# Halo rows, mask weights, input halves, weight tiles and the spill copy at the start of a conformer layer: when each is loaded

**Trace summary.** One profiled execution on the slowest core, in us unless ns is written; L12 is line 12 of the kernel. 1 busy time (PEld: TensorE's weight loads), 2 busy tenths in 40 slices (PEclk: granted clock), 3 DMA queues, 4 the chain that ended last, 5 costly groups with the idle time before them and its releaser, 6 DMA issues.

```text
span 2968.5 us, 49012 instructions; the slowest of 8 cores (2959.5 to 2968.5 us)
## 1 busy us (share of the span) xinstructions
PE 2896.5 (98%) x17753; PEld 1380.7 (47%) x17753; DVE 1836.9 (62%) x2823; ACT 521.2 (18%) x909; POOL 418.8 (14%) x517
## 2 busy tenths in 40 slices
PE   5999999999999999999999999999999999999997
PEld 2444555455554444444444444444444444444445
DVE  2467566756647877741688852246775677665467
ACT  2111111111112121030012021121111111111233
POOL 0000100010022041110023110130001000100420
PEclk9999999999999999999999999999999999999998
DMA  8764964498378677888868889964449645965633
GB/s 198 126 130 95 162 113 86 86 156 150 75 210 165 121 135 137 152 148 154 148 119 150 150 151 209 181 162 88 92 90 158 123 86 102 161 122 131 134 69 114
DMA packets 74090, 396.19 MB, mean 133 GB/s; under 512 B 9472, under 2 KB 13824, under 8 KB 34816
## 3 DMA queue, kind: packets, MB, share of 16 engines
q0 software_dynamic: 50096, 324.82, 62.4%
q1 hardware_dynamic: 23760, 68.24, 7.3%
HBM read 625.55 MB, written 67.11 MB: 233 GB/s over the span
## 4 chain that ended last, share of the span: by engine, by line
PE 91%; DVE 3%; DMA 3%; issue 2%; ACT 0%; POOL 0%; SPq 0%; DVEq 0%; POOLq 0%; ACTq 0%
PE ps L529 35%; PE ps L599 30%; PE ps L654 12%; PE ps L789 7%; PE ps L720 4%; DMA ring<-f1u 1%; PE ps L758 1%; DMA low<-xT 1%; DMA ring<-f1g 1%; DVE h L1260 1%; DVE low L1260 1%; DVE h L1876 0%; PE ps L837 0%; DVE rs L1255 0%; DVE rs L1881 0%
## 5 line engine op out<-in xcount | busy, mean ns | idle before, releaser
L529 PE MATMUL ps<-low,ring 128*128 128x512 bf16 (+1 forms) x4032 | 764.9, 349 | 2.8 <-DVE low L1743 2.8
L529 PEld LDWEIGHTS ps<-low,ring 128*128 128x128 bf16 x4032 | 347.6, 98 | 396.5 <-issue 16.7
L599 PE MATMUL ps<-low,ring 128*128 128x512 bf16 x1920 | 418.2, 379 | 0.0
L599 PE MATMUL ps<-h,ring 128*128 128x496 bf16 x1824 | 390.2, 374 | 0.0
L1718 DVE SCALAR_TENSOR_TENSOR h<-low,dww_sb,h 128x512 f32<-128x512 bf16 x480 | 361.4, 818 | 0.0
L599 PEld LDWEIGHTS ps<-low,ring 128*128 128x128 bf16 x1920 | 187.9, 98 | 226.5
L599 PEld LDWEIGHTS ps<-h,ring 128*128 128x128 bf16 x1824 | 177.7, 98 | 200.5 <-issue 3.1
L529 PE MATMUL ps<-h,ring 128*128 128x496 bf16 (+2 forms) x1024 | 204.7, 356 | 14.6 <-DMA ring<-f1g 8.2
L1528 DVE SCALAR_TENSOR_TENSOR tmp<-ps,tmp 128x496 f32<-128x496 f32 (+1 forms) x128 | 84.2, 679 | 126.5 <-PE ps L654 125.0
L1968 POOL TENSOR_TENSOR rs<-rs,sq 128x512 f32<-128x512 f32 x105 | 126.3, 1203 | 198.8 <-ACT sq L950 195.3
L529 PEld LDWEIGHTS ps<-h,ring 128*128 128x128 bf16 x1024 | 101.2, 99 | 110.4 <-issue 22.7
(11 more groups left out here) (195 smaller groups left out, 3179.9 us busy)
## 6 DMA issues: line engine op xcount, KB each, us to landing
ring<-win POOLq DMA_DIRECT2D x96, 1024.0 KB, 9.3
ring<-f1g POOLq DMA_DIRECT2D x22, 1024.0 KB, 13.3
ring<-f1u POOLq DMA_DIRECT2D x22, 1024.0 KB, 10.4
ring<-f2g POOLq DMA_DIRECT2D x22, 1024.0 KB, 12.0
ring<-f2u POOLq DMA_DIRECT2D x22, 1024.0 KB, 8.6
ring<-f1d POOLq DMA_DIRECT2D x16, 1024.0 KB, 10.5
hsp<-h POOLq DMA_DIRECT2D x32, 512.0 KB, 15.2
hsp<-low POOLq DMA_DIRECT2D x32, 512.0 KB, 13.8
```

Source lines behind the costliest of these rows:

```text
L529: ins = e.matmul(out, lhs(k), rhs(k), start=(first and k == 0), stop=(k == nk - 1), skip_group_check=True)
L599: ins = e.matmul(ps[:, b, lo:], w[:, k, :], xo[:, k, lo:], start=(k == 0 and m in (4, 3, 1, 6)), stop=(k == 7), skip_group_check=True)
```

**Old kernel.**

- median of 3 runs: 2982.98 us (2977.72 to 3314.76)
- profiled execution, its time: 2970.04 us
- its span, slowest core (of 2959.5 to 2968.5): 2968.5 us
- TensorE busy: 2896.5 us, 98% of the span
- VectorE, ScalarE, GpSimd busy: 62%, 18%, 14%
- mean granted TensorE clock, core 0: 0.991
- one VectorE product, one normalised chunk, one ScalarE silu in this stage: 0.67, 0.67, 0.58 us
- halo rows on VectorE: reciprocal and 16 products: 0.35 and 2.69 us
- sums of normalised x on VectorE behind the first B pair: 6.89 us
- ScalarE's change of function table: 1.28 us
- halo statistics, 16 small matmuls: 0.55 us
- last packets of the halo rows; first tile packet: 21.5; 23.3 us
- packets of 2 KB of x's second half and more, 57.8 to 64 us: 796
- DMA engines empty between x's second half and g2: 64.0 to 66.8 us

**Computes.**

```python
h = h + 0.5 * swiglu(rmsnorm(h, ffn1_norm), w_gate, w_up, w_down)   # f1: 2048 -> 5632 -> 2048
n = rmsnorm(h, mix_norm)
z = n @ w_in                       # u_a, v_a, glu_a, glu_b, gate_a, gate_b, 2048 columns each
y_a = spatial_gating(u_a, v_a, ...) @ w_a_proj      # 128x128 masks over positions, 8 groups
y_b = conformer_conv(glu_a, glu_b, dw_w, ...) @ w_b_proj   # causal depthwise, width 31
m = sigmoid(gate_a) * y_a + sigmoid(gate_b) * y_b
h = h + m @ w_out
h = h + 0.5 * swiglu(rmsnorm(h, ffn2_norm), ...)    # f2, same shape as f1
h = h + sigmoid(rmsnorm(h, ple_norm) @ w_ple_gate) * (p @ w_ple_proj)
out = rmsnorm(h, final_norm)
```

**Modification.**

- The load of the mask weights moves in GpSimd's queue from the head to behind the issue of the sixth tile (t == 5, u2); its memset on VectorE moves behind the sums that follow the first B pair.
- The halo rows move in SyncE's queue from behind x's half A to behind half B and a wait for g2; with them ScalarE's square moves behind the silu of block 5 of A, TensorE's statistics behind the first gate unit of B, the root behind that unit's silu, and VectorE's normalisation behind the product of block 0 of B.
- SyncE's wait ahead of x's half B is for u0 instead of g1.
- GpSimd's wait ahead of g2 is for x's second quarter of B instead of the last.
- VectorE's wait for x's half B moves from ahead of the first product to ahead of the normalisation of B.
- Each pair of copies to `hsp` waits for product 1 of a Strassen pair of its own (j = 3 to 6).

```diff
--- before.py
+++ after.py
@@ -683,7 +683,7 @@
                                 stat(s, B)
                             if x == A and s == "f1" and kind == "up" and f == 3:
                                 stat_x(B)
-                            if s == "f1" and x == A and f == 0 and kind == "gate":
+                            if s == "f1" and x == B and f == 0 and kind == "gate":
                                 stat_h(s)
                 js = pairs(s, i)
                 if halo and i == 0:
@@ -1060,6 +1060,11 @@
                         continue
                     for fl in range(2):
                         silu(s, x, 2 * j + fl)
+                        if s == "f1" and x == A and 2 * j + fl == 5:
+                            e.wait_ge(xh_ld, 16)
+                            square_h(s)
+                        if s == "f1" and x == B and 2 * j + fl == 0:
+                            std_h(s)
                         if s == "f1" and x == A and f_in(2 * j + fl):
                             lo, hi = f_in(2 * j + fl)
                             for dc in range(lo, hi):
@@ -1238,9 +1243,6 @@
                 e.wait_ge(x_ld[A][dc // 4], 16)
             square("f1", A, dc)
         std("f1", A)
-        e.wait_ge(xh_ld, 16)
-        square_h("f1")
-        std_h("f1")
         ffn("f1", "mix")
         mix(0)
         mix(1)
@@ -1589,16 +1591,23 @@
                             else:
                                 xns(s, vi, B, 5 * f - 5, 5 * f)
                         product(s, x, f)
+                        if x == B and s == "f1" and f == 0:
+                            xn_h(s, vi)
                         if x == A and s == "f2" and f == 3:
                             xns(s, vi, B, 15, 16)
                         if x == A and s == "f1" and f == 3:
                             recip(s, B)
+                            for q in range(4):
+                                e.wait_ge(x_ld[B][q], 16)
                             xns(s, vi, B, 0, 10)
                         if x == A and s == "f1" and f == 4:
                             xns(s, vi, B, 10, 16)
                             edge(s, B)
                     if x == B and j == 0:
                         x_sums(s)
+                        if halo:
+                            e.wait_ge(wm_ld, 16)
+                            e.memset(wmT[64:128, :, 0:64], 0.0).then_inc(wm_masked, 1)
                     if x == B and j == LEAD[s] - 1:
                         if s == "f2":
                             e.wait_ge(h_sp[B][3], 32)
@@ -1914,18 +1923,13 @@
         e.memset(onesD[:, :], 1.0 / D).then_inc(consts_ok, 1)
         e.memset(ident[:, :], 1.0).then_inc(consts_ok, 1)
         e.memset(onesF[:, :], 1.0 / D).then_inc(consts_ok, 1)
-        e.wait_ge(wm_ld, 16)
-        e.memset(wmT[64:128, :, 0:64], 0.0).then_inc(wm_masked, 1)
         e.wait_ge(vecs_ld, 16)
         e.wait_ge(ident_ok, 1)
         for q in range(4):
             e.wait_ge(x_ld[A][q], 16)
         recip("f1", A)
         xns("f1", V_F1, A, 0, NDC)
-        xn_h("f1", V_F1)
         edge("f1", A)
-        for q in range(4):
-            e.wait_ge(x_ld[B][q], 16)
         ffn("f1", V_F1, "mix", V_MIX)
         mix(0)
         mix(1)
@@ -1935,7 +1939,6 @@
 
 
     def pool_prog(e):
-        e.dma_start(out=wmT[:, :, :], in_=wsT_d.rearrange("p (g i) -> p g i", i=128)).then_inc(wm_ld, 16)
         p_start = before.index(order.index(("f2e", 0)))
         down_tile = {tile_of[s, "d", n]: (s, n) for s in ("f1", "f2") for n in range(16)}
 
@@ -2040,7 +2043,7 @@
                             conv_sums(p, c)
                             summed.add((p, c))
             if t == 4:
-                e.wait_ge(x_ld[B][3], 16)
+                e.wait_ge(x_ld[B][1], 16)
             if before[t] in down_tile and down_tile[before[t]][1] % 8:
                 add_to_h(down_tile[before[t]][0], down_tile[before[t]][1] - 1)
             if t == p_start:
@@ -2058,6 +2061,8 @@
             e.dma_start(out=ring[:, place[t], 0:nk_of(t) * 256], in_=wd[name][j]).then_inc(w_ld[place[t]], 16)
             if before[t] in down_tile and down_tile[before[t]][1] % 8 == 7:
                 add_to_h(*down_tile[before[t]])
+            if t == 5:
+                e.dma_start(out=wmT[:, :, :], in_=wsT_d.rearrange("p (g i) -> p g i", i=128)).then_inc(wm_ld, 16)
         sums("fin", B, 2, 4)
         sums("fin", A, 8, NDC)
         sums("fin", B, 4, 8)
@@ -2067,10 +2072,11 @@
         e.dma_start(out=vecs[:, :, :], in_=vecs_d.rearrange("p (v k) -> p v k", k=NDC)).then_inc(vecs_ld, 16)
         for q in range(4):
             e.dma_start(out=hl[:, A, 4 * q:4 * q + 4, :], in_=xTv[:, 4 * q:4 * q + 4, 0:TN]).then_inc(x_ld[A][q], 16)
-        e.dma_start(out=hh[:, :, :], in_=xhv).then_inc(xh_ld, 16)
-        e.wait_ge(w_ld[place[2]], 16)
+        e.wait_ge(w_ld[place[1]], 16)
         for q in range(4):
             e.dma_start(out=hl[:, B, 4 * q:4 * q + 4, :], in_=xTv[:, 4 * q:4 * q + 4, TN:T]).then_inc(x_ld[B][q], 16)
+        e.wait_ge(w_ld[place[4]], 16)
+        e.dma_start(out=hh[:, :, :], in_=xhv).then_inc(xh_ld, 16)
         e.dma_start(out=hmask[:, :], in_=hmask_d).then_inc(cst, 16)
         e.dma_start(out=dww[:, :, :], in_=dww_d.rearrange("p (c k) -> p c k", k=CW)).then_inc(cst, 16)
 
@@ -2097,6 +2103,7 @@
 
         e.wait_ge(xn_ok, at(xn_ok, ("f1", B, NDC - 1)))
         for q in range(4):
+            e.wait_ge(mm_ok, at(mm_ok, ("f1", "M", 1, LEAD["f1"] + q, 1)))
             for x in (A, B):
                 e.dma_start(out=hspv[:, x, 4 * q:4 * q + 4, :],
                             in_=xTv[:, 4 * q:4 * q + 4, x * TN:x * TN + TN]).then_inc(x_hsp[x], 16)
```

**Outcome.** New time over old: 0.9928, so faster.

The changed kernel took 2955.3 us (median of 4 runs, 2954.7 to 2957.1) against 2977.7 before in the same comparison (median of 3 runs, 2976.7 to 2983.0); the ratio is 0.9928, with a 95% interval of 0.991 to 0.9946: 21 us faster, 16 to 27. (Runs in which a whole die was held at a lower clock, here one of 3314.8 us of the kernel before, are left out of every ratio, median and count from here on.) The execution that was profiled took 2957.1 us, 13.0 less than the one before; its slowest core has a span of 2955.5 us, and the mean over the cores fell from 2963.9 to 2949.5.

A forecast was written before the change was run, and what follows sets the result against it. TensorE was taken as the bound, busy 98% of the span, losing time to waits and low clock; 1.8 + 3.7 + 14.3 = 19.8 us off medians and lowest runs gave 2961 us, range 2945 to 2980.

The forecast's parts named there:

- (d): Copies of x to the spill buffer, paced over Strassen pairs: no wait in H3, 2.2 us in H4; gain 14.3 us.
- slower rival: Waits for tiles return under the paced copies, 21.2 us in four Strassen pairs: 1.4 us slower than before, 2984; chance 0.08.
- (a): Mask weights out of the start: everything behind x's first half starts earlier, by 0 to 1.9 us; taken as 1.8.
- everything behind that half starts earlier: At the start, all work behind x's first half moves forward once the mask weights' load is gone; 1.8 us.
- (b): x's second half issued at u0's landing: x complete hardly before 64 us, u1 waited for 0.9 us, product wait gone.
- (c): g2 and u2 issued at x's second quarter: first B unit at 86.4 instead of 90.1; gain 3.7 us.
- first rival: x's last quarters are caught behind g2 and u2, first B unit 2.2 us later; total gain 13.9, 2967 us; chance 0.20.
- the 77: Time in us: statistics matmuls ending after it would show x's last quarters caught behind g2 and u2.
- Without clock loss: The 1.2 to 2.5 us wait for u4 in H4, taken as 2.2, costs no low clock afterwards.
- clock 1.00 from 80 to 200: Sign that the forecast is right: granted clock at 1.00 throughout 80 to 200 us.
- So it is kept: Stages after the early part have no fixed dates, so the whole 19.8 us gain lasts to the end.

The follow-up runs named there:

- e3: The kernel before with only the pacing of the copies added; ratio to the kernel before 0.9942.
- e2: The changed kernel with only the pacing of the copies undone, all eight going out when B is normalised; ratio to the kernel before 1.0049.
- e6: The changed kernel with only the mask weights' load put back to the head of GpSimd's queue; ratio to the kernel before 0.9934.
- e4: The changed kernel with only SyncE's wait ahead of x's second half put back from u0 to g1; ratio to the kernel before 0.9928.
- e7: The changed kernel with only VectorE's wait for x put back ahead of its first product; ratio to the kernel before 0.9961.
- e12: The changed kernel with two copy pairs issued at u2's landing, two at product 1 of the first and second Strassen pairs; ratio to the kernel before 0.9914.
- e9: The changed kernel with halo unit H4 behind product 2 instead of product 3 in the first Strassen pair; ratio to the kernel before 0.9936.
- e10: The changed kernel with copies early: two pairs at u2's landing, one at g3's, one at product 1 of the first Strassen pair; two runs, 2965 and 2966 us.

**Why the prediction came out right, and which steps missed.**

Forecast 2961 us and 19.8 us of gain; measured 2955.3 and 21 (16 to 27) by the ratio. The direction and the size held, the terms less well, and that 19.8 and 21 lie so close is in part luck. The 19.8 were summed on core 0 of the profiled execution; from that one to the profiled one of the changed kernel the slowest span fell by 13.0 us and the mean by 14.4. The other runs of the kernel before in that comparison were some 9 us slower than its profiled one, which nothing in the sum foresaw.

(d), the copies, 14.3 us: right. H0 to H5 fell by 13.3 us in the mean of the cores (81.6 to 68.3), on core 0 by 13.5 (82.8 to 69.3); one part of the change alone (e3) gives it, and taking it away (e2) loses it. H3 without a wait and H4 with one of 0.8 to 3.0 us are as forecast (2.2; core 0 has 2.86). The copies over four Strassen pairs cost no wait, so the slower rival did not come about. Their price was put too low, though: 9.8 us a pair of copies and engines about 0.85 busy. The 463 packets in 6.4 us at 92.7% of the earlier trace rows make 0.205 us a packet, by which estimate a pair of copies is 13.1 us; the engines were in fact 0.96 busy. It fitted, with little to spare.

(a), the mask weights, 1.8 us: too large in size. g0 was issued 1.3 us earlier in the mean, and put back alone (e6) the load moves g0 by 1.2 us; on core 0, g0's first matmul comes 1.0 us earlier. That "everything behind that half starts earlier" by as much is not shown: put back, the load leaves H0 (99.3) within the range in which that mark varies anyway (97.9 to 100.5).

(b), right in that the earlier issue of x brings nothing, which e4 shows. A wait for u1 of 0.9 us was forecast; three cores have one of 0.4 to 0.8 (3, 4 and 7), the others none.

(c), 3.7 us: right in its mechanism, too large in size. The statistics ended at 68.9 on core 0 (70.6 less 1.8 forecast), g2 landed at 69.3 and u2 at 74.9 (69.6 and 74.6 forecast). The first rival came about on two cores, 1 and 7, where the statistics end at 71.4 and 75.5: x's last quarter is caught behind the tiles. Core 7, from 64 to 72 us (packets, MB, share of 16 engines; the second row holds what is left of x):

```profile
q0 software_dynamic: 178, 1.33, 101.8%
q1 hardware_dynamic: 22, 0.04, 2.0%
```

Still its statistics end ahead of the 77 that the prediction set as the sign for this rival. But the first B unit came at 87.1 on core 0 (90.44, the end of four units, less 3.35), not at 84.6: u2's unit began 0.6 us later than forecast (75.2 against 74.6), and most of the rest is the low clock after the 2.21 us wait for u2. "Without clock loss", which I took from one row for H4, didn't hold for that wait: the four units took 15.23 us on cores 0 and 2 after 2.21 and 3.02 us, 13.55 on core 4 after 2.16. And core 0, from which the sum was made, was one of the cores with the longest product wait (5.34; four cores had 1.3 to 1.9). H0 gained 2.4 us in the mean, where (a) and (c) together promised 5.5, and not on every core: on 3 and 7, two of those with a short product wait, it came 1.7 and 3.7 us later than before. The forecast of clock 1.00 from 80 to 200 missed for the same reason; core 4 had the low clock in H4 as well (3.44 us for the unit instead of 2.03, after 3.01 us). That the halo rows' move brings nothing was assumed and not tried by itself.

"So it is kept": not quite. H5 comes 15.8 us earlier in the mean of the cores, the end 14.4; on core 0 it is 16.8 and 13.0, so that 3.8 us are given back there and 0.6 to 1.6 on the others. TensorE's waits on core 0 behind 200 us have a row that the kernel before doesn't have on that core:

```profile
PE ps L654 <- ACT tmp L1025: 3.3, 3, 1.6
```

These are waits for ScalarE in the down-projections, from 333 us on, long after the last copy. Cores 3, 4 and 7 have the same row with 0.5 to 1.9 us, but so have cores 5 and 6 of the kernel before with 1.8 and 0.2, and the sum over the cores goes from none (e7) over 1.4 (e12) and 1.6 (e3) to 16.0 us (e9). The DMA engines are full there in both kernels (core 0, 300 to 350 us, changed: packets, MB, share of 16 engines):

```profile
q0 software_dynamic: 1619, 7.91, 103.1%
```

The kernel before has 1622 packets and 99.2% in that stretch. So this is a wait that varies from execution to execution, and what sets it stays open.

That the runs show 21 us where the profiled pair shows 13 is for the most part the kernel before: its profiled execution, 2970.0, was the quickest of its first four. On another chip, with a median of 2970.8 before, the changed kernel (one run), e4 and e3 were 17.4, 15.5 and 13.0 us faster.

**What to carry to other kernels.**

Ask of a bulk transfer not whether there is bandwidth for it but what is issued behind it: here a weight tile that was issued while copies were queued had its first packet only after some 30 packets of them on each engine, 6 us (the earlier trace rows and e10), and without the copies queued ahead of it (e12) the wait in H3 was gone. Sum a gain from all cores rather than the slowest, since the slowest one is often the one with the largest removable wait. Two moves of one change can be worth nothing or less by themselves (g2 ahead of x's end, and the product's wait) and 2 to 3 us together, so undo them one at a time before judging either. And run one program more than once before a mark of 1 us is believed: the same start gave 97.9 and 100.1.

**What the runs showed that I had not expected.**

After two waits for tiles with the low clock in between, a core can stay at a granted clock of 0.81 for over 100 us with TensorE busy throughout, always together with its neighbour: 30.6 us a Strassen pair against 25.3, and 2994 to 3000 us in all. Five of six runs of the unpaced variant had it, five of 59 of the kernel before (by their spans and mean clocks), none of the paced ones. The cause stays open; where it comes, it costs some 25 us, more than the two waits ahead of it.
